# Half of each key and value unit's contraction moved in among the last modulation loads, with the half sums kept in SBUF

## The edit

Of each of the 16 k and v units, the two slots that hold rows 0 to 1023 of the contraction (`c` 0 and 1) are taken out of the heads and put first in `SLOTS`, 32 slots in all. 36 of the 64 modulation slots come before them, as before; the other 28 are spread before slots 0 to 23 (`ADA_OVER`). The first eight blocks of H are made after modulation slot 35, the last eight between slots 26 and 29. Each early half sum is copied from PSUM to SBUF by ScalarE (`early_evac`) and is added by VectorE in PSUM to the second half (`join`) before the convolution reads it. All 14 `own` blocks lie in the heads as filling, so a head has 8 unit slots and 28 `own` slots (12 and 20 before), and is 48 places long. More of the low parts in the heads go to VectorE (`POOL_SHARE` 7 of 12 for GpSimd there, 9 of 12 before). The `kv` slots have only gate and first projection as filling, the gate first. All four tiles of x are loaded at once, the landing ring at the end grows from 10 to 11 places, and the gate's bias is loaded in two halves into other buffers. The head's step numbers fall by about 10.

```diff
-    fill = [slot for b in range(10) for slot in block("own", b)]
+    slots = [("unit", h, u, c) for h in range(HEADS) for u in range(2) for c in range(2)]
+    fill = [slot for b in range(14) for slot in block("own", b)]
     for h in range(HEADS):
-        units = [("unit", h, u, c) for u in range(3) for c in range(4)]
-        if h == 0:
-            units.insert(2, units.pop(4))
-        slots += mixed(units, fill, [2] * 8 + [1] * 4)
-    slots += block("own", 10) + block("own", 11)
-    fill = block("own", 12) + block("own", 13)
-    for c in range(4):
-        fill += block("gate", c)
+        units = [("unit", h, u, c) for u in range(2) for c in (2, 3)] + [("unit", h, 2, c) for c in range(4)]
+        slots += mixed(units, fill, FILL_HEAD)
+    fill = [slot for c in range(4) for slot in block("gate", c)]
     for j in range(4):
         fill += block("proj_a", j, HEADS)
...
+    slots += mixed([slot for b in range(4) for slot in block("kv", b)], fill, FILL_KV) + fill
```

```diff
+FILL_HEAD = (4, 6, 6, 4, 1, 1, 1, 5)
+FILL_KV = (0,) * 5 + (2,) * 21 + (1,) * 38
...
+ADA_BANK = (0, 2, 0, 4)
+FIRST, EARLY = 36, 4
+ADA_OVER = 24
+H_LATE = {ADA_OVER + 2 + i: (8 + 2 * i, 9 + 2 * i) for i in range(4)}
+GATES_AT = -12
...
-        credit += POOL_SHARE[(n >= AT["own", 10, 0]) + (n > WINDOW_END)]
+        credit += POOL_SHARE[(n >= HEAD0) + (n > WINDOW_END)]
```

```diff
+            def early_evac(e):
+
+                def go():
+                    act.wait_ge(s["used"], AT["unit", e // 2, e % 2, 1] + 1)
+                    act.copy(partial[e], ps[:, 2 + e % 2, :]).then_inc(s["early"], 1)
...
+            def join(u):
+
+                def go(h):
+                    dve.wait_ge(s["used"], AT["unit", h, u, 3] + 1)
+                    dve.wait_ge(s["early"], 2 * h + u + 1)
+                    z = ps[:, (3 * h + u) % 2, :]
+                    dve.tensor_tensor(z, z, partial[2 * h + u], ALU.add).then_inc(s["joined"], 1)
...
             for n, slot in enumerate(SLOTS):
+                for m in ADA_BEFORE[n]:
+                    ada_turn(m)
+                if n == ADA_OVER + 1:
+                    mod_turn(3)
```

More of the change, by code:

```diff
@@ L46 @@
 SLOT = 512
-RAW, RAW_MORE = 6, 12
+RAW, RAW_MORE = 6, 15
 LEAD = {8: 5, 6: 3, 4: 2}
@@ L114, with ada_before, sync_order @@
 PLACE = [sum(WIDTH[:n]) for n in range(len(SLOTS) + 1)]
-HEAD0 = AT["unit", 0, 0, 0]
-GRID = PLACE[AT["unit", 1, 0, 0]] - PLACE[HEAD0]
+HEAD0 = AT["unit", 0, 0, 2]
+GRID = PLACE[AT["unit", 1, 0, 2]] - PLACE[HEAD0]
+def ada_before():
+    done, before = 0, []
+    for n in range(len(SLOTS)):
+        upto = FIRST + -(-(len(ADA) - FIRST) * n // ADA_OVER) if n < ADA_OVER else len(ADA)
+        before.append(range(done, min(upto, len(ADA))))
+        done = min(upto, len(ADA))
+    return before
+ADA_BEFORE = ada_before()
+def sync_order():
+    order, placed = [], 0
+    for m in range(len(ADA)):
+        while placed < ADA_OVER + 4 and m >= (28 + placed if placed < 6 else ADA_BEFORE[placed - 4].stop - 2):
+            order.append(("slot", placed))
+            placed += 1
+        order.append(("ada", m))
+    return order, placed
+SYNC_ORDER, SYNC_SLOTS = sync_order()
 LAST_SLOT = {slot[:2]: n for n, slot in enumerate(SLOTS) if slot[0] != "unit"}
 WINDOW_END = LAST_SLOT["kv", 3]
-LAND_IN = {"middle": range(RAW), "tail": (*range(RAW), 6, 7, 10, 11)}
-ADA_ROUNDS = [0] * RAW + [len(range(r, len(ADA), ADA_RING)) for r in range(ADA_RING)]
+LAND_IN = {"middle": range(RAW), "tail": (*range(RAW), 12, 13, 14, 10, 11)}
+ADA_ROUNDS = [0] * RAW + [len(range(r, len(ADA), ADA_RING)) for r in range(ADA_RING)] + [0] * 3
 LAND, LAND_VALUE, LAND_BEFORE = [], [], []
@@ L139 @@
         continue
-    count = 8 if at > WINDOW_END else 6 if what == "unit" or (what == "own" and b < 12) else 4
+    count = 8 if at > WINDOW_END else 6 if what == "unit" or what == "own" else 4
     turn = sum(SPLIT[:at]) % count
@@ L336, in hybrid_layer @@
         start_raw = [raw[:, r, :] for r in range(RAW)] + [b[:, c:c + SLOT] for b in (gA, gB, qB) for c in (0, SLOT)]
+        x_place = ExitStack()
+        x_more = sb("x_more", [P, 2, D], where=x_place)
+        x_place.close()
         Oh = sb("Oh", [P, KT, P], F32R)
@@ L342, in hybrid_layer @@
         mhalf = sb("mhalf", [P, 16])
+        gate_place = ExitStack()
+        gate1 = sb("gate1", [P, SLOT], where=gate_place)
+        gate_place.close()
         wbs = sb("wbs", [P, KT, 2, 16], F32R)
@@ L357, in hybrid_layer @@
         xT = sb("xT", [P, KT, N], where=begin)
-        xn = [sig[:, 4 * i:4 * i + 4, :].rearrange("p a n -> p (a n)") for i in range(2)]
+        xn = [sig[:, 4 * i:4 * i + 4, :].rearrange("p a n -> p (a n)") for i in range(2)] + [x_more[:, i, :] for i in range(2)]
         wba = sb("wba", [P, KT, 16], where=begin)
@@ L392, in hybrid_layer @@
         stq, sto = sb("stq", [P, 8], where=heads), sb("sto", [P, 8], where=heads)
+        sb("above_begin", [P, 1056], where=heads)
+        part_more = sb("part_more", [P, 4, SLOT], where=heads)
         heads.close()
+        partial = [sig[:, e, :] for e in range(8)] + [b[:, c:c + SLOT] for c in (0, SLOT) for b in (qB, gB)] + [part_more[:, e, :] for e in range(4)]
         late = ExitStack()
@@ L408, in hybrid_layer @@
         late.close()
-        gate = kB[:, 0, :, :].rearrange("p t n -> p (t n)")
+        start_raw += [kB[:, 0, t, :] for t in range(3)]
+        gate = [eN[:, :], gate1[:, :], gA[:, 0:SLOT], gA[:, SLOT:2 * SLOT]]
         m1 = kB[:, 1, 0, :]
@@ L528, in load, with load_ada @@
                 sp.dma_start(by_block(dst) if slot[0] == "unit" else dst, source(slot)).then_inc(arrival(n)[0], 16)
-            for m, (c, k) in enumerate(ADA):
+            def load_ada(m):
+                c, k = ADA[m]
                 if m >= ADA_RING:
@@ L533, in _, with x_steps @@
                 sp.dma_start(wide_raw[:, m % ADA_RING, :], ada_w[k * P:(k + 1) * P, ADA_COL[c]:ADA_COL[c] + WIDE]).then_inc(ada_landed[m % ADA_RING], 16)
+            for what, n in SYNC_ORDER:
+                if what == "ada":
+                    load_ada(n)
+                else:
+                    load(n)
             for n in LOAD_ORDER:
-                load(n)
+                if n >= SYNC_SLOTS:
+                    load(n)
         def h_ready(eng, k):
-            eng.wait_ge(s["h_lo"], k + 1 if k < KT // 2 else KT // 2 + (k - KT // 2) // 2 + 1)
-            if k > KT // 2:
-                eng.wait_ge(s["h_lo_dve"], (k - KT // 2 + 1) // 2)
+            eng.wait_ge(s["h_lo"], k // 2 + 1)
+            if k:
+                eng.wait_ge(s["h_lo_dve"], (k + 1) // 2)
+        def x_steps(m):
+            return [(t, step) for t in range(T) for at, step in X_STEP.items() if X_STRIDE * t + at == m]
         def turn_of(n):
@@ L586, in go @@
                     b = h + UNIT_CONV[UNITS[u]]
-                    act.wait_ge(s["used"], AT["unit", h, u, 3] + 1)
                     if UNITS[u] == "q":
+                        act.wait_ge(s["used"], AT["unit", h, u, 3] + 1)
                         act.wait_ge(s["conv_done"], ui)
@@ L698, in _ @@
             steps = [(end_of("own", b), own_exp(b)) for b in range(14)]
+            steps += [(PLACE[AT["unit", e // 2, e % 2, 1] + 1], early_evac(e)) for e in range(HALF)]
             def kv_evac(b):
@@ L791, in conv_rows, with gate_bias, go @@
                 act.dma_start(io["conv"], csT[:, :]).then_inc(s["cs_out"], 16)
[L793 to L796, removed]
+            def gate_bias(half):
+                def go():
+                    if half:
+                        act.wait_ge(s["on"], HEADS)
+                    else:
+                        act.wait_ge(s["own_done"], len(GATES))
+                        act.wait_ge(s["gates"], GATE_STEP["ba_ps"])
+                    for c in (2 * half, 2 * half + 1):
+                        act.dma_start(gate[c], bass.AP(io["ada_b"].tensor, io["ada_b"].offset + 2 * D + SLOT * c, [[0, P], [1, SLOT]])).then_inc(s[f"gb_load{half}"], 16)
+                return go
             def merged_high(j):
@@ L897, in mod_row, with ada_turn @@
                     act.wait_ge(s["ada_cps"], c)
[L898 to L902, removed]
+                act.copy(modr[:, SLOT:WIDE], ps[:, ADA_BANK[c] + 1, :]).then_inc(s["ada_row"], 1)
+            def ada_turn(m):
+                c, k = ADA[m]
+                for tile, step in x_steps(m):
+                    x_work(tile, step)
                 if m == 15:
@@ L909, in _ @@
                     mod_row(c - 1)
-                if m in H_PLACES:
-                    h_high(H_PLACES[m])
+                if m == 30:
+                    for n in range(EARLY):
+                        split_hi(act, n)
                 if m == 33:
@@ L914, in _ @@
                     act.activation(wbs[:, :, 0, :], wba[:, :, :], ACT.Copy).then_inc(s["wba_hi"], 1)
[L915 to L922, removed]
+                if m == FIRST - 1:
+                    for b in range(KT // 2):
+                        h_high(b)
```

(102 more changed lines are left out.)

128 lines of the change are left out of this document (57 added, 71 removed), and 24 rows, old and new, of the table STEP.

## The program it belongs to

```python
mod = silu(c) @ ada_w + ada_b                       # ada_w is 2048 x 6144, float32
shift, scale, gate = split(mod, 3)
h = rms_norm(x, norm_w) * (1 + scale) + shift       # 512 x 2048 on each core
z = h @ w_in                                        # q|k|v, gates, beta, decay, q_b|k_b|v_b, merge gates
o_a = gated_delta_rule(conv_silu(q, k, v), ...)     # 8 heads, each a chain of small matmuls
o_b = band_attention(q_b, k_b, v_b, bias)
merged = sigmoid(m_a) * (o_a @ w_proj_a) + sigmoid(m_b) * (o_b @ w_proj_b)
y = x + gate * (merged @ w_out)
```

## The kernel as it stood

| | before |
|---|---|
| time, median of 3 runs (lowest to highest) | 1073.72 us (1070.35 to 1078.42) |
| time of the profiled execution, slowest core's span | 1078.5 us |
| spans of the 8 cores | 1059.2 to 1078.5 us |
| PE busy | 971.8 us (90%) |
| DVE busy | 511.3 us (47%) |
| ACT busy | 450.2 us (42%) |
| POOL busy | 533.0 us (49%) |
| DMA | 200.99 MB, mean 186 GB/s |
| mean granted TensorE clock, core 6 | 0.971 of full speed |

### One profiled run, no edit

How to read it: one execution, slowest core, us unless ns; L and a number is a source line. 1 busy time by engine, 2 the same in 40 slices (tenths; PEclk the granted TensorE clock), 3 DMA queues, 4 the chain that set the end, 5 groups by cost and what they waited for, 6 DMA issues and landing times.

```text
span 1078.5 us, 17361 instructions; the slowest of 8 cores (1059.2 to 1078.5 us)
## 1 busy us (share of the span) xinstructions
PE 971.8 (90%) x6584; PEld 683.6 (63%) x6584; DVE 511.3 (47%) x937; ACT 450.2 (42%) x973; POOL 533.0 (49%) x503
## 2 busy tenths in 40 slices
PE   2586777899999999999999988999999998999876
PEld 0122145777777787878787866886555555778654
DVE  1013463355645545454546476336312117539866
ACT  1232133435455554545454456343311213447654
POOL 2002154566668675767667578467420227622221
PEclk9988888889999999999999999999999999999999
DMA  9898964454655564555646467567774655579996
GB/s 245 256 295 280 324 190 98 108 138 122 165 143 159 131 166 126 153 146 134 174 120 173 126 189 236 160 187 199 196 242 145 185 174 173 145 214 270 272 296 202
DMA packets 137605, 200.99 MB, mean 186 GB/s; under 512 B 11293, under 2 KB 63766, under 8 KB 136884
## 3 DMA queue, kind: packets, MB, share of 16 engines
q1 hardware_dynamic: 129024, 184.59, 60.4%
q10 hardware_dynamic: 8052, 14.66, 4.5%
q0 software_dynamic: 448, 0.65, 0.5%
HBM read 197.20 MB, written 2.66 MB: 185 GB/s over the span
## 4 chain that ended last, share of the span: by engine, by line
PE 65%; DMA 16%; DVE 7%; POOL 6%; issue 3%; ACT 2%; SPq 0%; ACTq 0%; POOLq 0%
PE ps L1854 28%; PE ps L1878 15%; DMA wide_raw<-in_ada_w 9%; PE ps L1598 3%; POOL wlo L559 3%; PE ps L1849 3%; PE ps L1839 3%; PE ps L1540 2%; DMA raw<-in_w_out 2%; PE ps L1873 2%; PE ps L1669 1%; PE ps L1656 1%; DVE wlo L559 1%; ACT whi L552 1%; DVE xT L1330 1%
## 5 line engine op out<-in xcount | busy, mean ns | idle before, releaser
L559 POOL TENSOR_TENSOR wlo<-raw,whi 128x512 fp32r<-128x512 f32 x213 | 289.6, 1369 | 278.6 <-ACT whi L552 278.1
L1854 PE MATMUL ps<-whi,H 128*128 128x512 f32 x892 | 326.5, 414 | 14.6 <-DVE wlo L559 9.3
L552 ACT ACTIVATE whi<-raw 128x512 fp32r<-128x512 f32 x340 | 209.0, 632 | 219.4 <-DMA raw<-in_w_in 95.9
L1854 PEld LDWEIGHTS ps<-whi,H 128*128 128x128 f32 x892 | 169.0, 189 | 84.3 <-issue 22.3
L559 DVE TENSOR_TENSOR wlo<-raw,whi 128x512 fp32r<-128x512 f32 x127 | 106.5, 844 | 155.9 <-ACT whi L552 155.3
L1854 PE MATMUL ps<-wlo,H 128*128 128x512 f32 x446 | 175.9, 394 | 0.0
L1878 PE MATMUL ps<-H,whi 128*128 128x512 f32 x352 | 120.4, 424 | 1.4 <-POOL wlo L559 1.4
L559 POOL TENSOR_TENSOR Ol<-raw,Oh 128x512 fp32r<-128x512 f32 x69 | 94.7, 1381 | 42.5 <-ACT Oh L552 42.3
L1839 PE MATMUL ps<-wide_raw,cz 128*32 128x512 f32 x256 | 71.6, 744 | 44.6 <-DMA wide_raw<-in_ada_w 43.3
L1854 PEld LDWEIGHTS ps<-wlo,H 128*128 128x128 f32 x446 | 85.1, 191 | 12.0 <-issue 0.5
L1505 POOL TENSOR_TENSOR H<-xT,H 128x512 fp32r<-128x512 f32 x12 | 17.9, 1499 | 117.6 <-ACT H L853 117.6
(11 more groups left out here) (300 smaller groups left out, 1562.7 us busy)
## 6 DMA issues: line engine op xcount, KB each, us to landing
raw<-in_w_in SPq DMA_DIRECT2D x384, 256.0 KB, 3.5
wide_raw<-in_ada_w SPq DMA_DIRECT2D x64, 512.0 KB, 10.0
raw<-in_ada_w SPq DMA_DIRECT2D x64, 256.0 KB, 4.2
raw<-in_w_out SPq DMA_DIRECT2D x40, 256.0 KB, 7.9
raw<-in_w_proj_a SPq DMA_DIRECT2D x24, 256.0 KB, 4.4
raw<-in_w_proj_b SPq DMA_DIRECT2D x20, 256.0 KB, 6.5
sig<-in_x ACTq DMA_DIRECT2D x4, 1024.0 KB, 12.5
gA<-in_w_out SPq DMA_DIRECT2D x12, 256.0 KB, 7.7
```

What stands on the lines that cost most here:

```text
L552: act.activation(by_block(part(n, 0)), by_block(landing(n)), ACT.Copy).then_inc(s["hi"], 1)
L559: eng.tensor_tensor(by_block(part(n, 1)), by_block(landing(n)), by_block(part(n, 0)).bitcast(F32), ALU.subtract).then_inc(s[sem], 1)
L1854: ins = mm(out, x, part(n, low), start=first and m == 0, stop=final and m == 2)
```

## Measured

Slower: a run takes 6.9% more time than it did.

The changed kernel takes 1149.62 us (median of 4 runs, 1147.63 to 1154.37) against 1074.95 us before (4 runs, 1070.35 to 1078.42): a ratio of 1.0688, 95% interval 1.0652 to 1.0723, so 6.9% slower. The profiled execution's slowest core has a span of 1145.8 us; before it was 1078.5.

The account below looks back on a forecast made before the run. The prediction took loads to bound the kernel until modulation ends at about 143 us, and PE to bound the heads; 1073.7 - 18 - 8 + 7 gave about 1055 us, range 1038 to 1071.

Parts of the forecast that it names:

- a gain of 26 us at the start and in the first head: Start and first head: 18 us net from moved modulation loads, plus 8 us from making of H and PE's idle.
- I charge 7 us of new PE waits: Heads: joins and more low parts on VectorE, perhaps 40 us busy of 54, cost 7 us of PE waits.
- The rival that the prediction gave: Heads: shorter heads stall PE 5 us or more in each of eight, near 1085 us; slower by over 1%: 0.08.
- The places of a head fall from 56 to 48: Heads: fewer places per head, named beside VectorE's added load as standing against the gains; no separate size given.
- The larger share of low parts on VectorE: Heads: with the joins, raises VectorE from some 28 us busy of 54 to perhaps 40; within the 7 us charge.
- Net 18 us: Start: 28 modulation loads moved save 49 us, units begin near 95 us not 143; their matmuls put 31 back.
- Another 8 us: Start and first head: making of H halved, its second half hidden; PE's 10 us idle shrinks, clock rises earlier; 8 us.

## Review

### Why the prediction was wrong

The prediction was 1055 us, with a gain of 26 us at the start and in the first head and a charge of 7 us for new waits; measured were 1149.6 us, 75 more than before.

**The main cause.** Each head now holds 36 slots of 256 KB whose weights must be split (a high part by ScalarE, a low part by GpSimd or VectorE) in 52 us of PE's work, where it held 32 in 58. The splits stand in the same in-order queues as the head's own steps. Both come late, PE waits 7.3 us a head (0.2 before), and its clock falls to half for 6.8 us a head (0.4 before). With the splits of the heads cut to an eighth of their columns on all three engines, and all else as it is, the kernel took 1083.0 us. That is level with the kernel before measured beside it (ratio 0.9999, 0.9982 to 1.0017), so 74 of the 75 us were gone; the eight heads took 425.8 us where they took 492.9, which is 67 less. Cutting GpSimd's alone gave 48 us, VectorE's 22, ScalarE's 16.

In the two traces the spans differ by 67 us: 8 gained at the start, 9.5 gained in the first head, 76 lost in the seven other heads, 15 lost behind them, and 7 gained in the second projection and the output.

**"I charge 7 us of new PE waits".** This is the step that failed. The profile before did show VectorE busy 28 of 54 us, and the prediction put it at 40 of 54 after, three quarters. Measured were 41.8 us a head, which is 66% of the 63.3 that a head took and 80% of the 52.1 that its matmuls wanted. What was wrong was to price that by feel, for the kernel as a whole: the charge was 7 us, and the seven heads after the first took 76 us more than the same heads before with the moved work taken off, some 11 us each. No engine was full (VectorE 66% busy where it had been 53, GpSimd 60 where it had been 69, ScalarE 50), so busy times alone do not show the loss. The rival that the prediction gave, 5 us or more of stall in each of eight heads and 1085 us, named the right mechanism and half its size: its 5 us were below the 7.3 of idle time measured, and it left out that PE's clock falls behind the waits, which cost another 3.4.

**"The places of a head fall from 56 to 48".** (A place is the unit in which the kernel counts its order of work and puts a head's steps on it.) The prediction used this without asking what it does to the steps. They moved by about 10 places while heads follow each other at 48, so the end of one head fell on the beginning of the one two after it: the output norm at place 110 (14 behind the second head's start) came behind that head's join at 12 and convolution at 13. Moving these steps by two places, and ScalarE's key copy by two, brought 28 us, over a third of the loss. Such collisions and the splits are not two separate sums: with the splits cut instead, nearly all of the loss went.

**"The larger share of low parts on VectorE" and the joins.** Giving GpSimd its old share of 9 of 12 low parts back gained 19 us. On top of the moved steps it gained nothing in the heads (466.2 us for all eight, and 463.2 with the steps moved alone). The joins, VectorE's additions of the half sums, cost some 20 us: with each cut to an eighth of its columns the kernel took 1130.7 us.

**"Net 18 us" at the start.** The mechanism was right, the size was off. On the slowest cores the first unit slot came at 107.8 us and not at 95, against 145.6 before: 37.8 us less, and 38 less by the medians of the eight cores. The last matmul of the first 36 modulation slots ended at 100.7 us, and then came 3.5 us of turning and the first blocks of H, which the early start leaves exposed. The 28 modulation slots that moved behind cost 26.3 us and their turns 3.6. The net is 8 us.

**"Another 8 us" from the making of H and the first head.** This came about, and it is hidden in the sum over the heads. The time from the last modulation matmul to 164 us, which the prediction took for the making of H alone, was not empty before: unit matmuls ran in it from 145.6 us on. The first head had 13.3 us of idle PE and 24.9 us at half clock before, and 6.7 and 10.2 after. It took 53.6 us where it took 76.3, and the moved work explains 13.2 of these 22.7 us, so 9.5 were gained. How much of the rest is due to the earlier beta and decay work and how much to H was not tested.

**After the heads**, up to the second projection, the kernel lost another 15 us that the prediction had not priced. The 128 gate matmuls take 47.8 us from start to start where they took 39.4. That they now stand singly between key and value slots for 22 of the 64 gate slots, and in pairs before, would explain it; it was not tested. The rest of the 15 us is not explained. With the splits cut these 15 us stayed, and cancelled most of what the start gave, which is why even then the kernel is only level with the one before.

### What to carry to other kernels

When work that needs little from the helper engines is taken out of a stage and work that needs much is put in, recompute what each helper must deliver per us of the bottleneck's work, and do not ask whether a helper would be full but whether its queue, with its longest item and longest in-order wait, still keeps ahead. Here no helper was more than two thirds busy in the time that a head took, and together they still held the bottleneck up for a tenth of it. Against the 52.1 us that PE wanted VectorE had 41.8 us to do, four fifths, where before it had 31.3 in 58.1. When a periodic schedule changes its period, check every step's place modulo the new period against those of the neighbours. And price a gap in the bottleneck of a stage that repeats by the number of repeats, with the clock it may lose added.

### What the runs showed of the hardware

**VectorE's low parts wait for GpSimd.** The same subtraction of two SBUF tensors on VectorE, 128 x 512 (`wlo`), took 0.75 us before, 1.15 after, and 0.70 with GpSimd's low parts cut. VectorE by lines and shapes (count, then busy us and mean ns), before, after, and with GpSimd's low parts cut:

```profile
L559 DVE TENSOR_TENSOR wlo<-raw,whi 128x512 fp32r<-128x512 f32 x27 | 20.1, 745 | 9.6 <-ACT whi L552 9.3
```

```profile
L607 DVE TENSOR_TENSOR wlo<-raw,whi 128x512 fp32r<-128x512 f32 x45 | 51.8, 1152 | 5.3 <-ACT whi L600 4.9
L607 DVE TENSOR_TENSOR Ol<-raw,Oh 128x512 fp32r<-128x512 f32 x31 | 36.4, 1173 | 7.3 <-ACT Oh L600 7.3
```

```profile
L610 DVE TENSOR_TENSOR wlo<-raw,whi 128x512 fp32r<-128x512 f32 x45 | 31.5, 700 | 6.4 <-ACT whi L600 6.0
L610 DVE TENSOR_TENSOR Ol<-raw,Oh 128x512 fp32r<-128x512 f32 x30 | 27.9, 928 | 9.2 <-ACT Oh L600 9.1
```

The clearest are the shortened ones. At 64 columns `wlo` took 0.67 us with GpSimd's low parts whole, and 0.27 with these cut too (VectorE by lines, with its own low parts cut, then with all splits cut):

```profile
L608 DVE TENSOR_TENSOR wlo<-raw,whi 128x64 fp32r<-128x64 f32 x45 | 30.1, 670 | 10.4 <-ACT whi L600 10.0
```

```profile
L611 DVE TENSOR_TENSOR wlo<-raw,whi 128x64 fp32r<-128x64 f32 x45 | 12.2, 271 | 7.3 <-ACT whi L601 6.8
```

So 0.4 us of each was no work of VectorE's. The output norm, for which PE waited in five of six heads, reads SBUF tensors too. It took 1.16 us, and 0.34 with GpSimd's low parts cut:

```profile
L1121 DVE SCALAR_TENSOR_TENSOR on<-o_nat,sto,gA 128x128 f32<-128x128 f32 x5 | 5.8, 1156 | 0.0
```

```profile
L1124 DVE SCALAR_TENSOR_TENSOR on<-o_nat,sto,gA 128x128 f32<-128x128 f32 x5 | 1.7, 343 | 0.0
```

The convolution steps, whose input `ps` is in PSUM, kept their 0.75 us in all these traces. The Trainium skill, "SBUF — State Buffer", section "Who interferes with whom", states that a VectorE instruction with two SBUF inputs contends with a GpSimd instruction that reads SBUF, and that the port pair which the two engines share is an exclusive lock. The traces agree: cutting GpSimd's 21 low parts a head took 7.0 us of VectorE's busy time away as well (41.8 to 34.8), with VectorE's own work unchanged. This may be part of why GpSimd's low parts cost most; how much of the 48 us it makes was not tested. The change gave VectorE 15 low parts a head where it had 8, and each cost half as much again as before. Why they cost so little more than alone in the kernel before, where GpSimd was busy for longer (40.4 us of 58.8, and 37.9 of 63.3 after), is not shown; the output norm took 1.08 us there already.

**Short waits cost clock.** In heads 1 to 6 of the kernel after TensorE's clock fell to its lower level, 1.2 GHz, eleven times, each time soon after a wait of 1.8 to 2.3 us, and of the twelve waits of that length eleven were followed by it. In five heads of the kernel after the granted clock was 0.95, with the steps moved 0.99, with PE idle for 36.7 and 31.4 us:

```profile
356.70:675.50 318.80, 282.10 (x2699) 218.40 (x2691) 209.67 (x387) 157.44 (x385) 188.85 (x185) 0.95 0.53 153
```

```profile
341.90:644.50 302.60, 271.16 (x2696) 208.55 (x2691) 208.85 (x387) 156.01 (x385) 192.75 (x186) 0.99 0.58 160
```

Nearly the same idle time, in shorter pieces, left the clock almost always at its upper level of 2.4 GHz; six waits of 1.6 to 1.7 us were not followed by a fall. The longest wait does not decide alone, though. With GpSimd's low parts cut PE was idle for only 18.4 us in five heads, and the clock was 0.97; in heads 1 to 6 it fell behind two waits of 1.8 us and behind three of six waits of 1.4:

```profile
342.60:635.30 292.70, 274.28 (x2697) 214.94 (x2690) 173.69 (x385) 156.98 (x385) 82.14 (x185) 0.97 0.60 166
```

Over a head of the kernel after 6.8 us at the lower level do 3.4 us less of work than at the upper, which with the 7.3 us of waits makes 10.7, against the 11 that a head took too long (63.3, with 52.1 by its matmuls: 58.1 before, less 48 unit matmuls at 0.255, plus 24 own ones at 0.259).
